# Retention as one pipeline over all heads, with an earlier first x row and earlier output weights

**Profile.** How to read it: one execution, slowest core, us unless ns; L and a number is a source line. 1 busy time by engine, 2 the same in 40 slices (tenths; PEclk the granted TensorE clock), 3 DMA queues, 4 the chain that set the end, 5 groups by cost and what they waited for, 6 DMA issues and landing times.

```text
span 2791.2 us, 37612 instructions; the slowest of 8 cores (2777.4 to 2791.2 us)
## 1 busy us (share of the span) xinstructions
PE 2199.0 (79%) x10152; PEld 952.0 (34%) x10152; DVE 1108.4 (40%) x1998; ACT 1169.8 (42%) x2193; POOL 1069.9 (38%) x1448
## 2 busy tenths in 40 slices
PE   1479798893899995786788886765777878798999
PEld 0234343441444442332233343322232322344444
DVE  3525343440212252154467141347465647413122
ACT  2324343451322222333566533435584755753111
POOL 1334443441033232995323227971514233202432
PEclk9689899996999997897899998966888989899999
DMA  7150402009345457323123284121010101217553
GB/s 162 46 66 20 61 20 44 20 28 183 101 89 107 84 92 165 83 31 61 31 32 60 61 189 126 31 46 15 16 31 16 31 16 37 40 31 234 76 78 88
DMA packets 134569, 191.83 MB, mean 69 GB/s; under 512 B 10592, under 2 KB 109792, under 8 KB 134112
## 3 DMA queue, kind: packets, MB, share of 16 engines
q0 software_dynamic: 97744, 96.77, 24.2%
q1 hardware_dynamic: 36624, 92.66, 9.9%
HBM read 246.85 MB, written 39.32 MB: 103 GB/s over the span
## 4 chain that ended last, share of the span: by engine, by line
PE 52%; issue 12%; ACT 11%; POOL 10%; DVE 9%; DMA 4%; SPq 1%; DVEq 0%; ACTq 0%; POOLq 0%
PE pf L882 13%; PE pf L870 11%; PE pf L807 7%; PE pf L858 4%; PE pf L786 4%; ACT nmask L1134 3%; PE pf L914 2%; DMA rwo<-ret_w_out 2%; PE pf L939 1%; POOL rt L1544 1%; POOL rt L1541 1%; DVE score L1329 1%; PE pf L929 1%; POOL rt L1542 1%; POOL qkr L1548 1%
## 5 line engine op out<-in xcount | busy, mean ns | idle before, releaser
L882 PE MATMUL pf<-wdn,uT 128*128 128x512 bf16 x2048 | 520.2, 411 | 29.1 <-DVE xacc L1275 24.8
L870 PE MATMUL pf<-hT,wup 128*128 128x512 bf16 x2048 | 498.3, 397 | 7.6 <-ACT rl L1051 7.6
L1509 POOL TENSOR_TENSOR uT<-rl 128x512 bf16<-128x512 f32 x256 | 270.7, 1058 | 523.6 <-ACT rl L1051 523.2
L1275 DVE TENSOR_TENSOR xacc<-xacc,pf 128x512 f32<-128x512 f32 x256 | 175.6, 686 | 418.8 <-PE pf L882 418.4
L882 PEld LDWEIGHTS pf<-wdn,uT 128*128 128x128 bf16 x2048 | 208.4, 104 | 310.7 <-issue 114.4
L1051 ACT ACTIVATE rl<-pf 128x512 f32<-128x512 f32 x256 | 152.2, 595 | 345.3 <-PE pf L870 343.1
L870 PEld LDWEIGHTS pf<-hT,wup 128*128 128x128 bf16 x2048 | 205.3, 102 | 267.0 <-issue 53.7
L1156 ACT ACTIVATE ebuf<-pf 128x512 bf16<-128x512 f32 x272 | 158.0, 594 | 112.8 <-PE pf L931 107.8
L1134 ACT ACTIVATE nmask<-score,bst 128x512 bf16<-128x512 f32 (+6 forms) x112 | 152.4, 1360 | 35.3 <-DVE bst L1370 33.6
L1439 POOL TENSOR_SCALAR nst<-nst 128x1 f32<-128x1 f32 x64 | 14.7, 229 | 391.8 <-ACT hb L985 391.0
L1384 DVE TENSOR_SCALAR_CACHE_REDUCE nmask<-score,bst 128x384 bf16<-128x384 f32 (+6 forms) x112 | 157.8, 1409 | 7.1 <-DVE bst L1390 0.5
(11 more groups left out here) (169 smaller groups left out, 3358.9 us busy)
## 6 DMA issues: line engine op xcount, KB each, us to landing
wup<-mlp_w_up POOLq DMA_DIRECT2D x32, 1024.0 KB, 8.9
wdn<-mlp_w_down POOLq DMA_DIRECT2D x32, 1024.0 KB, 8.3
xacc<-xs SPq DMA_DIRECT2D x24, 512.0 KB, 9.7
xb<-x SPq DMA_DIRECT2D x16, 512.0 KB, 4.6
og<-ogs SPq DMA_DIRECT2D x64, 128.0 KB, 2.0
ogb<-og SPq DMA_DIRECT2D x16, 512.0 KB, 7.3
xs<-xacc SPq DMA_DIRECT2D x16, 512.0 KB, 3.9
win<-dsa_w_in POOLq DMA_DIRECT2D x8, 1024.0 KB, 11.7
```

The source lines that it names most:

```text
L870: ins = pe.matmul(out=bank[:], lhsT=wup[j // 4][:, k, j % 4 * 128:(j % 4 + 1) * 128], rhs=hTh[2 * l][half][:, k, tb * 512:(tb + 1) * 512], ...
L882: ins = pe.matmul(out=bank[:], lhsT=uT[:, j, tl * 128:(tl + 1) * 128], rhs=wdn[part][:, j, :], start=(j == 0), stop=(j == NJ - 1))
L1275: dve.tensor_tensor(out=xacc[:, tl, sl], in0=xacc[:, tl, sl], in1=pf[BANK[u]][:], op=ALU.add).then_inc(*dn_a.up())
L1509: pool.tensor_tensor(out=uT[:, j, tb * 512:(tb + 1) * 512], in0=r[:], in1=r[:], op=ALU.mult).then_inc(*up_q.up())
```

**Timings so far.**

- median of 3 runs: 2790.99 us (2789.95 to 2792.29)
- the profiled execution, its own time: 2792.78 us
- span of its slowest core, core 5: 2791.2 us
- spans of the 8 cores: 2777.4 to 2791.2 us
- PE busy, whole span: 2199.0 us (79%)
- DVE / ACT / POOL busy: 1108.4 / 1169.8 / 1069.9 us
- DMA: 191.83 MB, mean 69 GB/s

**Task.**

```python
def reference(x, positions, ...):            # DEPTH 2: retention layer, then sparse attention layer
    for i in range(DEPTH):
        h = rmsnorm(x, attn_norm[i])
        x = x + (retention if i % 2 == 0 else sparse_attention)(h, ...)
        x = x + sq_relu_mlp(rmsnorm(x, mlp_norm[i]), mlp_w_up[i], mlp_w_down[i])

def retention(h, w_in, out_gain, w_out, pos):    # 4 heads, DK 256, DV 512, chunks of 128 tokens
    q, k, v, g = split(h @ w_in)
    q, k = rope(q, pos), rope(k, pos) * DK ** -0.5
    for each chunk, per head:
        scores = (q @ k.T) * decay_mask
        o = scores @ v + (q * q_decay) @ state
        state = state * chunk_decay + (k * k_decay).T @ v
    return (rmsnorm(o, out_gain) * silu(g)) @ w_out
```

**Patch.** Retention's units are put in a new order. The first six norms come first, then 16 steps of four chunks each (512 tokens), through all four heads without a break; beside each step stand the q and k blocks two steps ahead (in the first steps) or three, and in the first steps the norms that are left. The first three x rows are loaded ahead of all constants, x has four buffers, and the input weights are asked for after norms 1 and 3. The output weights are loaded by a unit (`lrw`) at chunk 2 of head 3; the first two tiles of `og` and x are read back from chunk 10 of head 3 on, and later tiles of `og` two ahead. Buffers are moved in SBUF so that these lifetimes fit.

```diff
+def startup(u):
+    return {"n": 2.0, "rt": 0.2}.get(u[0], cost(u))
...
-    def chunks(h):
-        def pre(c):
-            return [("v", h, c), ("g", h, c), ("s", h, c), ("st", h, c)]
-        u = pre(0)
-        for c in range(NT):
-            if c + 1 < NT:
-                u += pre(c + 1)
-            u.append(("o", h, c))
+    def chunks():
+
+        def pre(n):
+            h, c = divmod(n, NT)
+            u = [("v", h, c), ("g", h, c), ("s", h, c), ("st", h, c)]
+            if c == 2 and 1 <= h < RH - 1:
+                u.append(("lv", h + 1))
+            if (h, c) == (RH - 1, 2):
+                u.append(("lrw",))
+            if (h, c) == (RH - 1, 10):
+                u += [("lro",), ("og", 0), ("xo", 0), ("og", 1), ("xo", 1)]
+            return u
+        u = [[] for _ in range(4 * RH)]
+        for n in range(NT * RH):
+            if n == 0:
+                u[0] += pre(0)
+            if n + 1 < NT * RH:
+                u[n // 4] += pre(n + 1)
+            u[n // 4].append(("o",) + divmod(n, NT))
         return u
...
-    out, ready = [("rload",), ("lq", 0), ("lv", 0)], []
-    for t in range(NT + 2):
-        if t < NT:
-            out.append(("n", 0, t))
-            out += tables(t // 4)[t % 4 * 4:t % 4 * 4 + 4]
-        if t >= 2:
-            out.append(("nT", 0, t - 2))
-            if (t - 2) % 4 == 3:
-                ready += qk(0, (t - 2) // 4) + [("kt", 0, (t - 2) // 4)]
-        out += ready[:2]
-        ready = ready[2:]
-    out += [("lq", 1)] + ready
-    for h in range(RH):
-        loads = ([("lv", h + 1)] if h + 1 < RH else []) + ([("lq", h + 2)] if h + 2 < RH else [])
-        beside = []
-        if h + 1 < RH:
-            for tb in range(4):
-                beside += qk(h + 1, tb) + ([("kt", h + 1, tb - 1)] if tb else [])
-            beside.append(("kt", h + 1, 3))
-        out += loads + merge(chunks(h), beside)
+    out = [("rload",)]
+    norm = {t: [("n", 0, t)] + tables(t // 4)[t % 4 * 4:t % 4 * 4 + 4] for t in range(NT)}
+    for t in range(6):
+        out += norm[t] + {1: [("lq", 0)], 3: [("lv", 0)]}.get(t, []) + ([("nT", 0, t - 2)] if t >= 2 else [])
+    steps = [(h, tb) for h in range(RH) for tb in range(4)]
+    chunk = chunks()
+    made = 0
+
+    def make(upto):
+
+        nonlocal made
+        u = []
+        while made < min(upto, len(steps)):
+            h, tb = steps[made]
+            u += qk(h, tb)
+            if tb == 3 and h + 2 < RH:
+                u.append(("lq", h + 2))
+            u.append(("kt", h, tb))
+            made += 1
+        return u
+
+    for s in range(-1, len(steps)):
+        rest = []
+        for t in range(4 * s + 10, min(4 * s + 14, NT + 2)):
+            if s < 3:
+                rest += (norm[t] if t < NT else []) + [("nT", 0, t - 2)]
+        if s == 2:
+            rest += [("lq", 1), ("lv", 1)]
+        work = chunk[s] if s >= 0 else []
+        out += merge(work, make(s + (2 if s < 3 else 3)), rest, price=startup if s < 3 else cost)
     return out
...
     for t in tiles:
         if t + 1 in tiles:
             u.append(("oT", t + 1))
+        if t + 2 < NT:
+            u.append(("og", t + 2))
+        if t + 1 in tiles and t >= HT + 1:
+            u.append(("xo", t + 1))
+        if t + 2 < HT + 2:
+            u.append(("xo", t + 2))
         u += [("oM", t, 0), ("oM", t, 1)]
...
-    [("lro",)] + [("lm", 0, i) for i in range(4)] + work_ret_out(0),
+    [("lm", 0, i) for i in range(4)] + work_ret_out(0),
...
             if kind == "rload":
+                for t in range(3):
+                    sp.dma_start(out=xb0[t][:], in_=rows(dram["x"], t)).then_inc(*x0in[t].up())
+                sp.dma_start(out=gain[0][:], in_=dram["attn_norm"][0].partition_broadcast(128)).then_inc(gin[0].sem, 16)
                 sp.dma_start(out=posi[:], in_=dram["positions"].partition_broadcast(128)).then_inc(posin.sem, 16)
...
-            elif kind == "lro":
-                pool.wait_ge(*o_g.at(RH - 1, NT - 1))
+            elif kind == "lrw":
+                pool.wait_ge(*o_p.at(RH - 2, NT - 1))
                 pool.dma_start(out=rwo[:], in_=ret_w_out.rearrange("(j p) n -> p j n", p=128)).then_inc(*rwoin.up())
             elif kind == "lm":
...
+                if G == 0:
+                    pool.wait_ge(*o_g.at(RH - 1, NT - 1))
```

More of the change, by code:

```diff
@@ L61, in cost, with merge @@
             "v": 1.7, "g": 1.7, "s": 0.3, "st": 0.6, "o": 1.0, "qk": 1.7, "kt": 0.9, "bp": 4.0, "bf": 3.0, "L": 0.6, "P": 0.6, "ev": 1.5, "op": 2.2}.get(kind, 0.0)
-def merge(*streams, lead=1.0):
+def startup(u):
+    return {"n": 2.0, "rt": 0.2}.get(u[0], cost(u))
+def merge(*streams, lead=1.0, price=cost):
     streams = [s for s in streams if s]
-    total = [sum(cost(u) for u in s) or 1.0 for s in streams]
+    total = [sum(price(u) for u in s) or 1.0 for s in streams]
     total[-1] *= lead
@@ L80, in merge @@
         out.append(u)
-        done[best] += cost(u)
+        done[best] += price(u)
         at[best] += 1
@@ L375, in build @@
     sin = sb("sin", 12.5, [S], F32)
-    kdv = sb("kdv", 20.5, [RH], F32)
-    epsq = sb("epsq", 20.75, [RH], F32)
+    kdv = sb("kdv", 4.4375, [RH], F32)
+    epsq = sb("epsq", 4.46875, [RH], F32)
     gain_o = sb("gain_o", 24.5, [RH, RDV], F32)
@@ L383, in build @@
     wk = [sb("wk%d" % i, 73.5 + 4 * i, [KT, RDK], BF16) for i in range(2)]
-    wv = [sb("wv%d" % i, 81.5 + 8 * i, [KT, RDV], BF16) for i in range(2)]
+    wv = [sb("wv%d" % i, (144.5, 89.5)[i], [KT, RDV], BF16) for i in range(2)]
     wg = [sb("wg%d" % i, 97.5 + 8 * i, [KT, RDV], BF16) for i in range(2)]
-    qT2 = [sb("qT2%d" % i, 113.5 + 8 * i, [2, S], BF16) for i in range(2)]
-    kT2 = [sb("kT2%d" % i, 129.5 + 8 * i, [2, S], BF16) for i in range(2)]
-    ktm = [sb("ktm%d" % i, 145.5 + 8 * i, [NT, RDK], BF16) for i in range(2)]
@@ L389, in build @@
[L389 to L403, removed]
+    qT2 = [sb("qT2%d" % i, (120.5, 81.5)[i], [2, S], BF16) for i in range(2)]
+    kT2 = [sb("kT2%d" % i, (128.5, 152.5)[i], [2, S], BF16) for i in range(2)]
@@ new lines, in build @@
+    ktm = [sb("ktm%d" % i, (136.5, 196.5)[i], [NT, RDK], BF16) for i in range(2)]
+    Tst = sb("Tst", 160.5, [2, RDV], F32)
+    Sbf = [sb("Sbf%d" % i, 164.5 + 2 * i, [2, RDV], BF16) for i in range(2)]
+    tm = [[sb("tm%d%d" % (i, j), 168.5 + 8 * i + 2 * j, [512], F32) for j in range(4)] for i in range(2)]
+    vb = [sb("vb%d" % i, 113.5 + i, [RDV], BF16) for i in range(3)]
+    sg = [sb("sg%d" % i, 184.5 + 2 * i, [RDV], F32) for i in range(3)]
+    sgg = [sb("sgg%d" % i, 190.5 + 2 * i, [RDV], F32) for i in range(3)]
@@ L406, in build @@
+    sTm = [sb("sTm%d" % i, 119.5 + 0.25 * i, [128], BF16) for i in range(3)]
+    ogs = [sb("ogs%d" % i, 116.5 + i, [RDV], BF16) for i in range(2)]
+    ojunk = sb("ojunk", 118.5, [RDV], BF16)
+    posi = sb("posi", 81.5, [S], I32)
+    posf = sb("posf", 152.5, [S], F32)
+    ra0 = sb("ra0", 196.5, [512], F32)
+    rki = sb("rki", 198.5, [512], I32)
+    rkf = sb("rkf", 200.5, [512], F32)
+    xb0 = [sb("xb0%d" % i, (69.5, 77.5, 89.5, 93.5)[i], [D], F32) for i in range(4)]
     xacc = sb("xacc", 4.5, [HT, D], F32)
@@ L411, in build @@
     hTh = [[sb("hT%d%d" % (i, half), 88.5 + 16 * half, [KT, HS], BF16) for half in range(2)] for i in range(1, 4)]
-    gain = [sb("gain%d" % i, (93.5, 176.5, 180.5, 190.5)[i], [D], F32) for i in range(4)]
+    gain = [sb("gain%d" % i, (20.5, 176.5, 180.5, 190.5)[i], [D], F32) for i in range(4)]
     hb = [[sb("hb%d%d" % (i, j), (105.5, 190.5, 184.5, 194.5)[i] + 2 * j, [D], BF16) for j in range((3, 3, 3, 2)[i])]
@@ L417, in build @@
     rwo = sb("rwo", 120.5, [2 * KT, D], BF16)
-    ogb = [sb("ogb%d" % i, 152.5 + 4 * i, [RH * RDV], BF16) for i in range(2)]
+    ogb = [sb("ogb%d" % i, 168.5 + 4 * i, [RH * RDV], BF16) for i in range(2)]
     ogT = [sb("ogT%d" % i, 160.5 + 4 * i, [2 * KT, 128], BF16) for i in range(2)]
-    xr = [sb("xr%d" % i, 168.5 + 4 * i, [D], F32) for i in range(2)]
+    xr = [sb("xr%d" % i, 152.5 + 4 * i, [D], F32) for i in range(2)]
     ft = {f: sb("ft_" + f, at, [NT, w], F32) for f, w, at in (("sa", 64, 120.5), ("ca", 64, 124.5),
@@ L475, in build @@
     norms = [u[1:] for u in keys("n")]
-    x0in = slots("x0in", 3, tiles)
+    x0in = slots("x0in", 4, tiles)
     cin = mark("cin", ["all"], 16 * 9)
@@ L600, in x_tile @@
         if i == 0:
-            return xb0[t % 3][:]
+            return xb0[t % 4][:]
         if i == 3:
@@ L631, in sync_program @@
             if kind == "rload":
+                for t in range(3):
+                    sp.dma_start(out=xb0[t][:], in_=rows(dram["x"], t)).then_inc(*x0in[t].up())
+                sp.dma_start(out=gain[0][:], in_=dram["attn_norm"][0].partition_broadcast(128)).then_inc(gin[0].sem, 16)
                 sp.dma_start(out=posi[:], in_=dram["positions"].partition_broadcast(128)).then_inc(posin.sem, 16)
                 sp.dma_start(out=inv[:], in_=K["inv128"]).then_inc(posin.sem, 16)
```

(24 more changed lines are left out.)

**Estimate beforehand.** It took the late first x row, TensorE's idling under the norms and the output weights' wait to hold retention back; gains of 45 (weights), 8 (retained rows) and 52 (earlier retention) make 105: 2791 - 105 = 2686 us, range 2662 to 2716.

**After the run.** Change in run time: +1.6%.

The changed kernel takes 2835.65 us (median of 4 runs, 2833.15 to 2841.72) against 2790.89 us before: ratio 1.0162, 95% interval 1.0149 to 1.0175, about 45 us slower.

What follows compares the result with a forecast made beforehand.

Steps and rivals of the forecast that it cites:

- The output weights' wait goes: Between retention and output projection: weights asked for near head 3's third chunk, 2 us of wait kept, a gain of 45.
- Retained rows loaded two tiles ahead: Output phase: loading retained rows earlier takes some of the 7.6 and 8.4 us waits, 8 us for all.
- First row at about 6 us, first chunk at about 65: Start: with x first in the queue, these times, and some 15 us of TensorE's retention work done by then.
- The other 450 us of work at the 89% busy of a mixed stretch: Rest of retention: priced at the old kernel's busy share with chunks and projections mixed (102.4 of 115), giving 506 us.
- TensorE's work is 465 us in either: Retention: TensorE's work, 41.6 + 423.8 us, stays unchanged by the new order.
- 6 us for the steps that also carry norms: Early retention: these steps are tighter for ScalarE, VectorE and GpSimd, so 6 us more; retention ends at 577, gain 52.
- The strongest way to a slower time: Retention: chunk, norm and projection block each other in 13 mixed steps, 10 us each, costing 130; about 2816 us; slower 0.03.

Runs made afterwards that it cites:

- the pipeline: The changed kernel's new order of steps, here with each rotation directly behind its projection and nothing else changed against the changed kernel: 2674.63 us, ratio to before 0.9583.

**Why the prediction was wrong.**

The forecast was 2686 us, a gain of 105; the kernel took 2835.65, a loss of 45.

**The main cause of the loss** is where the new order puts the rotation of q and k. It stands just ahead of the unit of TensorE that needs its result or the PSUM bank it frees, and behind chunk work that VectorE and GpSimd can only do after TensorE and ScalarE have done their part of it. In nearly every 512-token step TensorE therefore stopped twice, some 5 us before the k transposes and some 4 us before the next projection, and ran at half clock for a few microseconds after. The number that shows it: with each rotation set directly behind its projection, and nothing else changed, the kernel took 2674.63 us instead of 2835.65, and a step 28.4 us instead of 41.1. The same edit on the old order of units (with the new loads) took that kernel from 2727.17 to about 2672 us, so the new order costs 108 us with late rotations and only 2 to 3 with early ones.

**The account of the loss, by the two traces.** From the start to the end of retention, TensorE waited for rotations (projections and transposes together) 79 us before and 159 us after, 80 more. Its busy time grew from 465 to 503 us with the same matmuls, 38 more, at a lower granted clock (0.91 and 0.87 over that time). All its other idle time shrank by about 23 us; that the chunks began under the norms is the likely reason. Together 95 us, which is how much later retention ended (632 and 727 us). The output weights gave 44 back (47 us lay between the end of retention and the first output projection, 3 us do now) and what follows was 6 to 7 us shorter: net 44 to 45.

Point by point:

- *The output weights' wait goes, 45 us.* Right: the first output projection begins 3 us after the last chunk, where a load of 46.68 us stood in the chain.
- *Retained rows loaded two tiles ahead, 8 us.* About right: from the first output projection to the end before took 2112 us (2790.9 - 679.0) and after 2105 (2835.65 - 730.3), so 6 to 7 us, and no load of these rows is left in the chain.
- *First row at about 6 us, first chunk at about 65.* The row was there at 4.97 us (thirteen loads had stood ahead of it, not twelve); the first chunk's projections ran at 81 us, 16 later than thought and 76 sooner than before.
- *The other 450 us of work at the 89% busy of a mixed stretch, 506 us.* This is the step that failed: from 143 us to the end of retention TensorE was busy 76% (442.55 of 586 us). The 89% belonged to one order of units, in which rotations met the chunks at changing places and k was transposed a block later. The new order interleaves each step for itself, so the same alignment returned in nearly every step, and it was a bad one. With it went the claim that TensorE's work is 465 us in either: the same matmuls take longer at a lower granted clock, and busy time was 38 us more.
- *6 us for the steps that also carry norms.* Too small, and its effect stood behind the larger one. Even with the rotations directly behind their projections, the early chunks won nothing: the old order with the same loads and the rotations moved took 2671.45 and 2672.96 us, the pipeline 2674.63. Its lead of 49 matmuls at 143 us was gone by 320 us; between these times TensorE idled 20 us, against 10 in the old order.
- *The strongest way to a slower time*, units holding each other up for 10 us in every one of 13 mixed steps, 2816 us in all, is close to what happened: 8.9 us a step (41.1 - 32.2), and 2835.65 us. The steps measured had no norms in them; it was chunk work that held up the rotations. What was brought against it, that the old mix ran at 89%, was the same error. The order of units, which the kernel writes out as a list, had to be read for what stands between a rotation and its reader.

The forecast's 2686 us is near the 2674.63 of the kernel with the rotations moved, but by luck: that kernel's steps take 28.4 us, not the 32.2 of the mixed stretch that the forecast was priced from, and its early start brought nothing. The gain comes from loads (64 us, the old order of units with the new loads against before) and from the rotations' place (55 us in the old order of units, 161 us in the new).

What stays open: moving only the k transposes half a block later took 35 us off, where 75 were expected; 29 us of the wait returned at the projections (58.5 to 87.6 us), and why they return there was read from the order of units and not tested. Which units would have to be spaced in the first steps, so that the early start pays, was not tried.

**What to carry to other kernels.**

When every engine follows one order of units, the place of a unit that costs TensorE nothing still matters, since it costs VectorE and GpSimd their turn. Here it paid to put such work directly behind what it reads, ahead of work whose own input is still being made, with a few units between it and its reader. A busy share read from one interleaving does not carry over to another: walk one step of the new order, engine by engine, and ask at each wait how long the tour back takes. A periodic order repeats its alignment every period, a bad one too.

**What the runs showed of the hardware that was not expected.**

A stop costs well beyond its own length. In the changed kernel, after a stop of 4.95 us, the eight matmuls of a projection some 3 us later still took 3.21 us instead of 1.89; over retention, 38 us of extra busy time stand beside 80 us of extra waiting. With each rotation directly behind its projection, and the long stops gone with it, the granted clock was 1.00 from 320 to 480 us, against 0.88 in the changed kernel and 0.91 before, and TensorE was busy 150 of 160 us. All eight cores of the chip ran so, each at a mean granted clock of 0.908 to 0.915 over its whole span, against 0.890 to 0.895 in the changed kernel. The Trainium skill (TensorE: Matmul & The Clock Gate, Part 1) tells of a current limit that takes a die to 13/16 of the clock once three of its cores run dense matmuls. The trace does not agree for this stretch of this execution: the clock granted there was 1.00 on all eight cores, each of them busy 149 to 150 of the 160 us.
